# Eight late groups of modulation weights moved from TensorE in the attention stages to VectorE beside the even projection

### Which function is being tuned?

```python
x = first_block(x, ...)
# second_block, D = 1024, 512 latent and 256 context tokens, two layers:
for layer in range(2):
    ml = split(silu(c) @ ada_w[layer] + ada_b[layer], 6)          # ada_w: 2 x 1024 x 6144
    mc = split(silu(c_ctx) @ ada_w[layer] + ada_b[layer], 6)
    a_lat = modulate(rms_norm(h_lat, norm1_w[layer]), ml[0], ml[1])
    a_ctx = modulate(rms_norm(h_ctx, norm1_w[layer]), mc[0], mc[1])
    o = even_mixer(...) if layer == 0 else odd_mixer(...)
    h = h + ml[2] * o
    h = h + ml[5] * sq_relu_mlp(modulate(rms_norm(h, norm2_w[layer]), ml[3], ml[4]))
```

### Which lines change?

Groups 16 to 23 are now computed by VectorE beside the even projection, with a class `ModulationLate` that shares its code (`Weighed`) with the one of the first projection. Its 64 products are dealt to the units by `SHARES` (two at unit 4, then one at odd units and three at even units, none at the even units of the six transposes, seven at unit 25, ahead of that unit's panel), its weights arrive in 512 KB parts in two thirds of `aT`, and the third third and a new tile hold the sums. The projection runs on 7 banks, since bank 7 collects, and ends with the copy, the fold and the biases. The attention stages keep four groups each (8 to 11 at units 3, 5, 8 and 11 of the dilated stage; 12 to 15 in the scan stage), each batch folded in its stage. The biases of the first two heads are loaded at the end of the first projection. In the scan stage `outputs(0)` is moved ahead of `gain(2)`, and GpSimd multiplies by the gate before the normalization and not after it. The rooms and shares of the first eight groups are dealt anew.

```diff
                     eng.wait_ge(full, u + 1)
                     ev(eng, u % banks).then_inc(freed[me], 1)
                 p = panel_of[u]
+                before_panel = stream and me == "dve" and stream.shares[u] > 4
+                if before_panel:
+                    stream.weigh(eng, u)
                 if p is not None and panels[p][2] == u + 1:
                     part_of_panel(eng, me, p + parts)
-                if stream and me == "dve":
+                if stream and me == "dve" and not before_panel:
                     stream.weigh(eng, u)
+                if twice and u == len(units) - 1:
+                    if me == "dve":
+                        stream.finish(eng, 1, stream.first, Modulation.BATCH, 1, True)
+                if twice and me == "act" and u == stream.summed_at(stream.pairs - 1) + 1:
+                    stream.copy(eng, 2 * stream.pairs)
                 if then and u + 1 == (10 if stagger else len(units) - 2 * (len(units) // KT)):
                     then[me](eng)
                 if stagger and me == "act":
...
         if twice:
             @block.gpsimd
             def _(pool):
+                stream.clear(pool)
                 normed.beside(pool)
-        if stream:
+        elif stream:
             @block.gpsimd
             def _(pool):
...
-        self.sums[0] = c.enter_context(self.E.nc.sbuf_tensor("ada_sums", [P, 2, 2, 512], FP))
+FIRST, EARLY, LAST = 8, 12, 16
+
+
+class Weighed:
...
+    def through(self, u):
+
+        return min(sum(self.shares[:u + 1]), 16 * self.pairs)
+
+    def unit_of(self, count):
+
+        return [u for u in range(len(self.shares)) if self.through(u) >= count][0]
+
+    def summed_at(self, pair):
+        return min(self.unit_of(16 * (pair + 1)) + 3, self.last_sum)
...
-    ROOMS = "FKIGAFKIGAFKGIAG"
-    BEFORE_JOB = {2: (5,), 3: (6, 7, 8), 4: (9, 10, 11), 5: (12, 13, 14), 7: (15,)}
-    SUMMED_AT = (9, 16, 25, 35)
-    TURNED_UNITS = (16, 17, 18, 19, 28, 29, 30, 31)
...
+    def pieces_until(self, sp, unit):
+
+        while self.fetched < len(self.order) and (unit is None or not self.before(self.fetched) or self.unit_of(self.before(self.fetched)) < unit):
+            self.fetch_piece(sp, self.fetched)
+            self.fetched += 1
+
...
     def weigh(self, dve, u):
-
-        done = sum(self.share_of(v) for v in range(u))
-        for m in range(min(done, 64), min(done + self.share_of(u), 64)):
+        for m in range(self.through(u - 1) if u else 0, self.through(u)):
             pair, k, s = m // 16, m % 16 // 2, m % 2
             q = 4 * pair + k // 2
-            room = self.ROOMS[q]
-            w, total, c = self.rooms[room][:, k % 2], self.sums[pair % 2][:, s], self.cs[:, k, 30 + s:31 + s]
+            room = self.order[q]
+            w, total, c = self.rooms[room][:, k % 2], self.sums[pair % 2][:, s], self.c_of(k, s)
             if m == 0:
                 dve.wait_ge(self.silus, 2)
             if m % 4 == 0:
-                dve.wait_ge(self.piece_in[room], 32 * (1 + len([i for i in range(q) if self.ROOMS[i] == room])))
+                dve.wait_ge(self.piece_in[room], 32 * (1 + self.order[:q].count(room)))
             if k == 0:
                 if pair >= 2 and s == 0:
                     dve.wait_ge(self.full, 2 * (pair - 1))
...
                 last = dve.scalar_tensor_tensor(out=total, in0=w, scalar=c, in1=total, op0=ALU.mult, op1=ALU.add)
             last.then_inc(self.added, 1)
 
...
+    def beside(self, pe, u):
+        for pair in range(self.pairs):
+            if self.summed_at(pair) == u:
+                self.add_partitions(pe, pair)
+
+    def add_partitions(self, pe, pair):
+        if pair == 0:
+            pe.wait_ge(self.cleared, 3)
+        pe.wait_ge(self.added, 16 * (pair + 1))
+        for half in range(2):
+            for s in range(2):
+                at, row = 32 * (2 * half + s), 2 * (self.first + 2 * pair + half) + s
+                last = pe.matmul(self.E.ps[at:at + 32, 7 * BANK:8 * BANK], self.pick[:, 31 - row:63 - row], self.sums[pair % 2][:, s, half, :],
+                                 start=(pair == 0), stop=False, tile_position=(0, at), skip_group_check=True)
+        last.then_inc(self.full, 2)
+
     def clear(self, pool):
...
+    def copy(self, act, count):
+        act.wait_ge(self.full, count)
+        act.activation(self.rows[:], self.E.bank(7), ACT.Copy).then_inc(self.copied, 1)
+
+    def fold(self, pe, nth):
+        pe.wait_ge(self.copied, nth)
+        for n in range(4):
+            last = pe.matmul(self.E.bank(7)[:, 32 * n:32 * n + 32], self.rows[:, n * P:(n + 1) * P], self.E.fold, start=True, stop=True)
+        last.then_inc(self.folded, 1)
+
+    def finish(self, dve, layer, g0, g1, nth, weights):
+        E, b0 = self.E, VEC_AT["ada_b_2"] + 48 * layer
+        dve.wait_ge(self.folded, nth)
+        dve.tensor_tensor(E.mod[:, layer].rearrange("p (g n) s -> p n g s", n=4)[:, :, g0:g1],
+                          E.bank(7, P).rearrange("p (n g s) -> p n g s", n=4, s=2)[:, :, g0:g1],
+                          E.vcol[:, b0:b0 + 48].rearrange("p (g n) -> p n g", n=4)[:, :, g0:g1].unsqueeze(3).to_broadcast([P, 4, g1 - g0, 2]),
+                          ALU.add).then_inc(self.biased, 1)
+        if not weights:
+            return
+        dve.wait_ge(self.biased, nth)
+        for which, (name, m) in enumerate((("norm1_w_2", 1), ("norm2_w_2", 4))):
+            w = E.vcol[:, VEC_AT[name] + 8 * layer:VEC_AT[name] + 8 * layer + 8].unsqueeze(2).to_broadcast([P, 8, 2])
+            dve.scalar_tensor_tensor(out=E.nw[:, layer, which], in0=E.mod[:, layer, 8 * m:8 * m + 8, :], scalar=1.0,
+                                     in1=w, op0=ALU.add, op1=ALU.mult)
+
+
...
+class Modulation(Weighed):
...
+    ORDER = "FKIGAFKIGAGAIGAA"
+    SHARES = [0 if u < 1 else 1 if u // 4 in (4, 7) else 3 if u % 4 == 1 else 2 for u in range(36)]
+    at, late, last_sum = 30, "A", 35
...
+class ModulationLate(Weighed):
+
+
+
+
+    ORDER = "AB" * 8
+    SHARES = [0] * 4 + [2] + [1 if u % 2 else 0 if 26 <= u < 32 else 3 for u in range(5, 40)] + [0] * 2
+    SHARES[25] += 6
+    at, late, last_sum = 0, "AB", 39
+
+    def __init__(self, E, c):
+        flat = E.aT[:].rearrange("p k t -> p (k t)").rearrange("p (r k h n) -> p r k h n", r=3, k=2, h=2)
+        Weighed.__init__(self, E, c, "ada_late", 1, LAST - Modulation.BATCH, dict(A=flat[:, 0], B=flat[:, 1]), self.ORDER,
+                         [c.enter_context(E.nc.sbuf_tensor("ada_late_sums", [P, 2, 2, 512], FP)), flat[:, 2]], self.SHARES)
+        self.cs = c.enter_context(E.nc.sbuf_tensor("ada_late_c", [P, KT, 2], FP))
+        self.rows = c.enter_context(E.nc.sbuf_tensor("ada_late_rows", [P, 512], FP))
...
+        H.first_bias, H.bias_in = sb("dil_first_bias", [P, 2, 512]), sem("dil_first_bias")
+
+        def first_bias(sp):
+            for h in range(2):
+                sp.dma_start(H.first_bias[:, h, :], E.cst("alibi")[:, 512 * h:512 * h + 512]).then_inc(H.bias_in, 16)
...
-                    act.wait_ge(stream.added, 4 * 12)
+                    act.wait_ge(stream.added, 4 * 7)
...
-        gates["units"] = after_pieces(16, gates["units"])
+        gates["units"] = after_pieces(14, gates["units"])
         turned_inputs = turns(4, H.i)
-        turned_inputs[0:2] = [after_pieces(14, turned_inputs[i:i + 1])[0] for i in range(2)]
+        turned_inputs[0:2] = [after_pieces(13, turned_inputs[i:i + 1])[0] for i in range(2)]
         gemm(E, "proj1", [group(0, "f", qT, lambda n: act_copy(qT[:, n, :], scale=-0.125)), group(1, "f", kT, None), by_features(2),
                           followed(group(3, "f", H.q, silu(H.q)), turns(2, V)), by_features(5),
                           followed(group(4, "f", H.f, forget), turned_inputs), gates], banks=7, ahead=ring, normed=normed,
-             stream=stream)
+             stream=stream, then_fetch=first_bias)
...
-        bias, reset = sb("dil_bias", [P, HEADS, 512]), sb("hg_reset", [P, S])
+        bias, reset = sb("dil_bias", [P, HEADS - 2, 512]), sb("hg_reset", [P, S])
+        bias_of = lambda h: H.first_bias[:, h, :] if h < 2 else bias[:, h - 2, :]
...
-        multiplies = lambda u: u % 4 >= 2 if u < 4 else u % 4 < 2
-        group_of = lambda u: FIRST + 2 * (u // 4) + u % 2
+        multiplies = lambda u: u in MULTIPLIES
+        MULTIPLIES = (3, 5, 8, 11)
+        group_of = lambda u: FIRST + MULTIPLIES.index(u)
         last_of_batch = [u for u in range(n) if multiplies(u) and group_of(u) == stream.BATCH - 1][0]
+        folded_at = last_of_batch + 2
         with nc.Block() as block:
             @block.sync
             def _(sp):
-                for h in range(HEADS):
-                    sp.dma_start(bias[:, h, :], E.cst("alibi")[:, 512 * h:512 * h + 512]).then_inc(bias_in[h // 2], 16)
-                    if h == 1:
-                        sp.dma_start(reset[:], E.cst("reset32")).then_inc(reset_in, 16)
```

(99 more changed lines are left out.)

51 lines of the change are left out of this document (16 added, 35 removed).

### What does the profiler show before the change?

How to read it: one execution, slowest core, us unless ns; L and a number is a source line. 1 busy time by engine, 2 the same in 40 slices (tenths; PEclk the granted TensorE clock), 3 DMA queues, 4 the chain that set the end, 5 groups by cost and what they waited for, 6 DMA issues and landing times. The chain is left out here.

```text
span 2830.3 us, 51152 instructions
## 1 busy us (share of the span) xinstructions
PE 2681.0 (95%) x21429; PEld 2078.3 (73%) x21429; DVE 1403.9 (50%) x2215; ACT 993.2 (35%) x1764; POOL 392.4 (14%) x336
## 2 busy tenths in 40 slices
PE   8987989999999999899999999999997888999998
PEld 7764654544544886666899999997886777788887
DVE  6665542322323514744576666754454554543445
ACT  4234331111112224255443333235374545433223
POOL 0014120000000401344100000000004564100000
PEclk9999999999999999999999999999999999999999
DMA  6547819999994222020112121212210000232232
GB/s 257 202 146 281 302 60 393 417 411 418 417 410 205 67 62 66 3 62 27 46 50 74 59 82 67 74 60 64 90 37 33 4 4 30 93 100 95 90 103 74
DMA packets 142282, 391.54 MB, mean 138 GB/s; under 512 B 17431, under 2 KB 75706, under 8 KB 129306
## 3 DMA queue, kind: packets, MB, share of 16 engines
q1 hardware_dynamic: 129866, 200.24, 20.8%
q10 hardware_dynamic: 12240, 188.75, 16.0%
HBM read 382.41 MB, written 5.77 MB: 137 GB/s over the span
## 5 line engine op out<-in xcount | busy, mean ns | idle before, releaser
L2513 PE MATMUL ps<-mlp_h_high,mlp_w_high 128*128 128x384 f32 (+2 forms) x512 | 171.9, 336 | 0.0
L2513 PE MATMUL ps<-mlp_h_high,mlp_w_low 128*128 128x384 f32 (+2 forms) x512 | 171.2, 334 | 0.0
L2513 PE MATMUL ps<-mlp_h_low,mlp_w_high 128*128 128x384 f32 (+2 forms) x512 | 171.1, 334 | 0.0
L2513 PE MATMUL ps<-mlp_x_high,mlp_w_high 128*128 128x384 f32 x456 | 154.0, 338 | 4.6 <-DVE mlp_x_low L2419 2.5
L2513 PE MATMUL ps<-mlp_x_low,mlp_w_high 128*128 128x384 f32 x456 | 152.9, 335 | 0.0
L2513 PE MATMUL ps<-mlp_x_high,mlp_w_low 128*128 128x384 f32 x456 | 152.8, 335 | 0.0
L2142 DVE TENSOR_TENSOR hT<-hT,ps 128x512 f32<-128x512 f32 x128 | 79.1, 679 | 92.5 <-PE ps L1968 92.5
L4152 PE MATMUL ps<-odd_x_high,conv_w_parts 128*128 128x512 f32 (+1 forms) x448 | 120.1, 356 | 0.0
L1973 PE MATMUL ps<-e_wg,aT 128*64 128x512 f32 x512 | 112.6, 592 | 2.6 <-DVE e_sel L2110 2.6
L1973 PE MATMUL ps<-e_wu,aT 128*64 128x512 f32 x512 | 113.4, 595 | 0.0
L2017 PE MATMUL ps<-ring,e_hidT 128*64 128x512 f32 x512 | 113.4, 595 | 0.0
(11 more groups left out here) (650 smaller groups left out, 6795.4 us busy)
## 6 DMA issues: line engine op xcount, KB each, us to landing
mlp_ring<-in_mlp_w_dram SPq DMA_DIRECT2D x64, 1024.0 KB, 5.1
e_wg<-in_w_gate_dram ACTq DMA_DIRECT2D x15, 4096.0 KB, 16.2
e_wu<-in_w_up_dram ACTq DMA_DIRECT2D x15, 4096.0 KB, 15.1
ring<-in_w_down_dram ACTq DMA_DIRECT2D x15, 4096.0 KB, 13.4
ring<-in_ada_w_dram SPq DMA_DIRECT2D x16, 2048.0 KB, 8.3
h_rest<-in_ada_w_dram SPq DMA_DIRECT2D x26, 512.0 KB, 4.9
ring<-in_w_in_dram SPq DMA_DIRECT2D x6, 2048.0 KB, 10.6
proj_ring<-in_even_w_in_dram SPq DMA_DIRECT2D x8, 1024.0 KB, 5.2
```

What stands on the lines that cost most here:

```text
L2513: last = pe.matmul(out, wp, xp, start=start and i == 0, stop=stop and i == 2, skip_group_check=True)
```

### How fast was the old version?

| | before |
|---|---|
| median of 3 runs | 2830.76 us |
| lowest, highest | 2821.94, 2832.39 us |
| profiled execution: time, span | 2832.32, 2830.3 us |
| PE busy | 2681.0 us (95%) |
| PEld busy | 2078.3 us (73%) |
| DVE busy | 1403.9 us (50%) |
| ACT busy | 993.2 us (35%) |
| POOL busy | 392.4 us (14%) |
| mean DMA rate | 138 GB/s |

### Faster or slower?

New time over old: 1.0043, so close to no change.

| | before | changed |
|---|---|---|
| time, median of 7 runs each | 2829.15 us (2821.94 to 2832.39) | 2840.72 us (2837.18 to 2843.06) |
| ratio, 95% interval | | 1.0043 [1.0033, 1.0054] |
| span of the profiled execution | 2830.3 us | 2838.9 us |

The change made the kernel 0.4% slower, where 0.5% faster was forecast.

The account below looks back on a forecast made before the run. TensorE was taken to set the pace where the change acts, though not everywhere equally: 2830.8 us less 20.0 won in the attention stages plus 6.6 paid in the even projection gives 2817.4 us, with a range of 2806 to 2829 us.

Parts of the forecast that it names:

- VectorE has the room: 44.88 of 156 us busy, it would come to 127.: Even projection: VectorE, busy 44.88 of 156.00 us, can take 64 products, 82 us, and would come to 127 us.
- Four sums at 2.1 + 2.1 us, 1.4 us of waits, 1 us of fold: 6.6 us.: Even projection: TensorE's added cost is 6.6 us, from four sums over partitions, waits for VectorE and the added fold.
- The term for waits: Even projection: TensorE waits 1.4 us for VectorE at the four sums over partitions, as in the first projection.
- The slower case: Even projection: VectorE's queue starves TensorE by 25 us and the dilated stage hides its share: about 2840 us; slower 0.09.
- Its other condition: Dilated stage: for the slower time of about 2840 us, this stage also hides all of its share of the gain.
- 20.0 us won in attention.: Two attention stages: 26.0 us at most from products, waits and gate products, less 6 us taken back, leaves 20.0 us.
- The forecast's 17.0 us for half of the products: Two attention stages: 8 of 16 groups costing TensorE 33.9 us leave, so 17.0 us go.
- GpSimd's gate product of 1.3 us: Tail of the scan stage: GpSimd's gate products of 1274 ns leave it, once, 1.3 us.
- the waits for weights were to fall by 4.5 of 6.5 us: Two attention stages: with half the traffic, 4.5 of TensorE's 6.5 us of waits for weight transfers go.
- 6 were forecast: Dilated stage: shorter TensorE work lengthens waits before transposes (9.6 us) and scores (4.3 us), taking back 6 us.
- The wait for the biases: Attention stages: VectorE's 3.2 us wait for the first biases ends, since they are loaded before the stage.

### Why was the prediction wrong?

The forecast was 2817 us, 0.5% faster, by 20 us won in the two attention stages and 6.6 us paid in the even projection. The kernel became 0.4% slower (2840.72 against 2829.15 us, ratio 1.0043 [1.0033, 1.0054]).

**The main cause is a circle through SyncE's one queue in the even projection.** SyncE asks for the next weights of the projection only after it has asked for parts of the late modulation weights, and these requests wait for rooms that VectorE's products must free. VectorE in turn stands in its queue at a weight half that needs the weights just asked for, with the products behind it. Once round takes 7.0 us of transfer, 1.1 us of ScalarE and 11.7 us of VectorE's instructions, 19.8 us, and TensorE needs only 16.9 us for the same job (one set of projection weights). By the seventh job VectorE was 13.6 us late. TensorE uses up its lead, then stands 18.9 us at the third sum over partitions and 4.5 us at an evacuation. From first to last product the even projection takes 188.6 us, where it took 155.4: 33.2 us more, 24.0 of them idle time of TensorE.

That the circle, and not the amount of work, makes the kernel slower was shown from both sides, each time with the third sum placed seven units later. That placement alone gave 178.6 us for the stage and a ratio of 1.0036 to the kernel before. With the parts asked for in GpSimd's queue besides, the stage took 168.5 us and the kernel came to 0.9981 [0.9969, 0.9992] of the time before. With the parts left in SyncE's queue, and the same 64 products moved ahead of the weight halves, it took 167.4 us and the kernel came to 0.9972 [0.9957, 0.9988]. In both, VectorE's lateness of 13.6 us at the seventh job was 1.3 us.

So of the 33.2 us, 10.0 went with the later sum, 10.1 or 11.2 more with the circle, and 12.0 to 13.1 stayed. The split between the first two depends on the order of the edits, since the circle was never cut with the sum at its old place. What stayed is, in the kernel with two queues, 7.5 us of busy time of TensorE, 5.2 of them its sums and the fold, and 5.6 us of idle time, mostly one wait of 5.5 us for an evacuation. What the lost eighth bank costs wasn't timed by itself.

Point by point:

- *"VectorE has the room: 44.88 of 156 us busy, it would come to 127."* This is the step that failed. The 127 us were near the mark (119.5 us of 189), but the conclusion, that the work fits into the idle time, wasn't. VectorE's idle time was waiting: ahead of ScalarE's weight halves it stood up to 15.0 us at a time and 86.1 in all before (between 925 and 1095 us). The products were put behind these halves, and the request for the next weights was put behind the rooms that the products free. So the new work pushed out the very thing that ends the wait. Either of the two moved away was enough to end that. The Trainium skill, page "PSUM — Partial Sum Buffer", section "Engine vs sequencer instructions", states: "ScalarE/VectorE/GpSimdE queues are strict FIFO." VectorE agrees with it here: it stood 7.66 us at one weight half with the products behind it in the queue.
- *"Four sums at 2.1 + 2.1 us, 1.4 us of waits, 1 us of fold: 6.6 us."* The sums took 3.0 + 2.1 us and the fold 1.0, so TensorE's own work was sized well. The term for waits was the miss: 1.4 us, taken from the first projection, against 24.0. VectorE splits weights in the first projection too (28 low halves, with 40.0 us of waits for ScalarE), so that isn't what sets the two stages apart. In the first projection the parts go to five rooms and in the even one to two; whether more rooms alone would have opened the circle wasn't run.
- *The slower case was named, with its size.* It read: long products in VectorE's queue starve TensorE by 25 us, about 2840 us. The starving was 24.0 us and the time 2840.72 us, but it had a chance of 0.09 and the mechanism only half: not the length of the products alone, since with the circle cut and the sum later the same products cost TensorE 4.6 to 5.6 us more of idle time and not 24.0, but the requests that wait for their rooms. Its other condition, that the dilated stage hides its whole share, didn't hold, and 13.6 us that no forecast had were won behind the even projection. That the time agrees within 1 us is luck.
- *"20.0 us won in attention."* 11.0 us were won up to the even projection: 2.8 in the first projection, which had no term, 7.2 in the dilated stage and 1.4 in the scan stage, less 0.4 behind them. The forecast's 17.0 us for half of the products were nearly right (33.9 to 17.9 us, 16.0 less), and so was GpSimd's gate product of 1.3 us: from VectorE's last scaling to the output projection's first product it is 3.3 us where it was 4.6. But TensorE's busy time in the two stages fell by 11.8 us only (108.5 to 96.6). The products that stayed took 4.2 us longer; the transposes went from 298 to 330 ns each. The mean granted clock fell from 0.92 to 0.89 at the same time, and I put the 4.2 us down to it without a run that shows it. And TensorE's idle time, which was to fall, rose by 3.2 us (27.5 to 30.8). With half the groups the waits for weights were to fall by 4.5 of 6.5 us; they fell by 2.0, as the last group of the scan stage alone waited 4.46 us. The second and third of the stage's four groups are multiplied at 275.14 and 278.87, right after each other, so the last group's weights, asked for at 277.3 when the second had left its room, land at 286.3, and the halved traffic (DMA share 0.42 in place of 0.79) doesn't help. In the dilated stage the waits ahead of the transposes grew from 9.6 to 13.7 us while those ahead of the scores fell from 4.3 to 2.1: 1.9 us taken back there, where 6 were forecast. The wait for the biases, 3.2 us on VectorE, is gone, but not one for one in TensorE's time. This part of the change is a gain by itself: with the last eight groups left out of the kernel altogether, it took 0.9945 [0.9925, 0.9965] of the time before.
- *What stays open.* After the even projection the profile of the changed kernel is 13.6 us shorter than that of the kernel before, 2.2 us of it up to the first product of the convolution in the odd layer and 10.5 us from there to the end of that layer's scan. No forecast had it. The six other kernels that were run have the same odd layer and show 401.2 to 406.2 us for it where the changed one shows 399.9 and the kernel before 410.4. So 4 to 9 us of it go with all of them, even with the one without the eight late groups, and the rest may be scatter of single executions. No run was made for its cause.

### What carries over to other kernels?

Before work is put into the idle time of an in-order engine, look at what it waits for in that time and whether the new work will stand ahead of that wait or behind it; then follow the loop (who frees the room, who asks for the next transfer, what stands ahead of that request in the same queue, what waits for it) and hold its length against the pace of the engine that must not stop. A queue that issues transfers for two streams couples them: in these runs a request that had to wait held up every request behind it, at a DMA share of 0.37. A second queue mends that, and so does an order in which the room is free before the other stream's request is due. And when a wait at one point vanishes as the point is moved, look first for where it turns up next, since here the late engine stayed late.

### What did the runs show of the hardware?

- A wait of TensorE cost more than its length. In the changed kernel TensorE did nothing from 1040 to 1050 us, and its granted clock read 0.50, the lower of its two levels (1.2 GHz); it was still at 0.64 on average from 1050 to 1060 us, when TensorE worked again. The eight products of the third sum, at 1052, took 1057 to 1064 ns each; the shortest of the others took 592. TensorE's busy time in the stage rose by 9.1 us, of which the sums and the fold are 6.1; I put the other 3.0 down to the clock, by difference.
- Transfers asked for by GpSimd landed about as soon as those by SyncE (4.9 and 4.7 us for parts of 512 KB), with 1.04 to 1.67 us of GpSimd's time for two requests.
- A transfer of 1 MB asked for right behind two parts of 512 KB landed after 7.0 us (median), and after 5.1 us (median) in the two kernels with the circle cut, one with a single issuing queue and one with two. In the latter the one that was asked for 0.02 us after a part took 7.7 us.
- Halving the scan stage's traffic (283 to 148 GB/s) didn't shorten TensorE's waits for weights there (3.1 us in all before, 4.5 after), since what came late was the request, and not the transfer.
